# A four-column float32 product without use in front of eight runs of narrow float32r products

**Profiler page.** The page is one execution under the profiler, slowest core; times in us unless marked ns, Lnnn a source line. Parts: engine busy times, 40 slices in busy tenths (PEclk is TensorE's granted clock), DMA queues, the critical chain, the costliest instruction groups (busy, mean ns, idle before and its releaser), DMA issues.

```text
span 1186.7 us, 18987 instructions
## 1 busy us (share of the span) xinstructions
PE 1179.2 (99%) x7592; PEld 1043.9 (88%) x7592; DVE 862.0 (73%) x1213; ACT 677.7 (57%) x1036; POOL 65.5 (6%) x86
## 2 busy tenths in 40 slices
PE   9999999999999999999999999999999999999998
PEld 8888889969988888888888888998888899879996
DVE  7977766886887767787766677677776668666875
ACT  6766644547665555655554457566554545566463
POOL 1501000200010000000000022000000000000000
PEclk9999999999999999999999999999999999999999
DMA  8865656664656656656655553256655665536450
GB/s 305 305 195 180 194 176 204 210 174 137 202 189 187 190 173 195 202 172 212 192 173 173 190 177 125 74 194 193 192 184 178 194 215 173 185 125 184 144 171 35
DMA packets 65398, 215.85 MB, mean 182 GB/s; under 512 B 8352, under 2 KB 12064, under 8 KB 65184
## 3 DMA queue, kind: packets, MB, share of 16 engines
q1 hardware_dynamic: 62608, 210.64, 55.5%
q10 hardware_dynamic: 2704, 4.02, 1.0%
HBM read 212.70 MB, written 1.93 MB: 181 GB/s over the span
## 4 chain that ended last, share of the span: by engine, by line
PE 97%; DVE 1%; DMA 1%; ACT 0%; issue 0%; SPq 0%; POOL 0%; DVEq 0%; POOLq 0%
PE psum L509 96%; DMA raw<-in_slots 1%; PE psum L920 0%; DVE small L2308 0%; PE psum L1062 0%; ACT whi L1253 0%; PE psum L880 0%; PE psum L970 0%; PE psum L1011 0%; PE psum L1203 0%; PE psum L673 0%; DVE qkc L2678 0%; DVE wlo L1864 0%; PE psum L956 0%; ACT vn L1637 0%
## 5 line engine op out<-in xcount | busy, mean ns | idle before, releaser
L509 PE MATMUL psum<-x,whi 128*128 128x512 f32 (+1 forms) x2512 | 633.2, 343 | 0.2 <-DVE x L1935 0.2
L1864 DVE TENSOR_TENSOR wlo<-raw,whi 128x1024 fp32r<-128x1024 f32 (+2 forms) x402 | 474.2, 1191 | 162.1 <-ACT whi L1253 159.1
L1253 ACT CAST whi<-raw 128x1024 fp32r<-128x1024 f32 (+2 forms) x402 | 405.4, 1022 | 156.0 <-PE psum L509 151.2
L509 PE MATMUL psum<-x,wlo 128*128 128x256 f32 x1960 | 430.7, 279 | 0.0
L509 PEld LDWEIGHTS psum<-x,wlo 128*128 128x128 f32 x1960 | 366.7, 188 | 58.2 <-DVE wlo L1980 0.4
L509 PEld LDWEIGHTS psum<-x,whi 128*128 128x128 f32 x2512 | 382.1, 188 | 2.3 <-issue 1.2
L509 PE MATMUL psum<-g,whi 128*128 128x512 f32 x704 | 218.7, 392 | 0.0
L509 PEld LDWEIGHTS psum<-g,wlo 128*128 128x128 f32 x704 | 132.2, 188 | 29.5
L509 PE MATMUL psum<-whi,x 128*128 128x512 f32 (+1 forms) x512 | 140.6, 375 | 0.0
L509 PE MATMUL psum<-g,wlo 128*128 128x256 f32 x704 | 139.2, 279 | 0.0
L509 PEld LDWEIGHTS psum<-g,whi 128*128 128x128 f32 x704 | 106.8, 188 | 0.0
(11 more groups left out here) (317 smaller groups left out, 775.6 us busy)
## 6 DMA issues: line engine op xcount, KB each, us to landing
raw<-in_slots SPq DMA_DIRECT2D x371, 512.0 KB, 4.2
raw<-in_slots SPq DMA_DIRECT2D x16, 384.0 KB, 3.3
raw<-in_slots SPq DMA_DIRECT2D x16, 256.0 KB, 2.9
h<-conv_mem SPq DMA_DIRECT2D x8, 284.0 KB, 5.0
mkv<-in_mem ACTq DMA_DIRECT2D x1, 1024.0 KB, 12.4
memt<-in_mem_cols ACTq DMA_DIRECT2D x1, 1024.0 KB, 15.7
conv_mem<-hc SPq DMA_DIRECT2D x3, 288.0 KB, 2.2
h<-conv_mem SPq DMA_DIRECT2D x4, 142.0 KB, 2.9
```

Source lines behind the costliest of these rows:

```text
L509: return pe.matmul(o, l, r, start=start, stop=stop, skip_group_check=True)
L1253: act.copy(held(B.whi[:, i % SPLIT, :], *n), held(B.raw[:, i % RAW, :], *n)).then_inc(*s.hi.now(i))
L1864: dve.tensor_tensor(held(B.wlo[:, i % SPLIT, :], *n), held(B.raw[:, i % RAW, :], *n), held(B.whi[:, i % SPLIT, :], *n).bitcast(F32), ALU.s ...
```

**Starting point.**

| what | value |
|---|---|
| median of 3 runs | 1188.57 us (1187.46 to 1189.18) |
| profiled execution, span | 1186.7 us |
| TensorE busy (PE) | 1179.2 us, 99% of the span, 7592 products |
| TensorE weight loads (PEld) | 1043.9 us, 88%, 7592 loads |
| VectorE, ScalarE, GpSimd busy | 862.0, 677.7, 65.5 us |
| the chain of work that ended last | PE 97%, DVE 1%, DMA 1% |
| granted TensorE clock | 1.00 |

**Reference program.**

```python
u = hn @ a_w_in[layer]                                            # 1024 -> 1792
h = h + jnp.concatenate([primary, mem_out], axis=-1) @ w_o[layer] # 1024 -> 1024
...
proj = jnp.einsum('bsd,dn->bsn', h, w_in[l])                      # second block
...
merged = (jax.nn.sigmoid(ga) * jnp.einsum('bsw,wd->bsd', ya, w_a[l])
          + jax.nn.sigmoid(gb) * jnp.einsum('bsw,wd->bsd', yb, w_b[l]))
```

**Patch.** A helper `settle` issues one float32 product of the constant `ones` (128x128) with four of its columns into a bank of PSUM whose contents nobody reads afterwards (the run's own bank where that run starts afresh, else a free one). `pair` calls it in eight slots, after the wait for the rounded weights and before the first narrow product; nothing else is changed. Here `start` is the flag that opens an accumulation.

```diff
+SETTLE = {AIN + 12: 4, WO0: 0, WO1 + 1: 2, QK2: 2, QK2 + 3: 7, QK2 + 5: 7, AQK2 + 1: 7, WA2 + 2: 2}
...
+    def settle(b):
+
+        mm(bank[b][:, 0:4], ones[:], ones[:, 0:4], True, True)
+
     def pair(xi, k0, slot, b, ks, start, stop, gen=None):
 
         side(slot)
         h, l = weights(slot, len(ks), 256)
         pe.wait_ge(*s.hi.at(slot))
+        if slot in SETTLE:
+            settle(b if start else SETTLE[slot])
         for i, kc in enumerate(ks):
             k = kc % 4
```

**Forecast.** TensorE, busy for 99% of the span and 97% of the chain of waits, was taken as the bound. 1188.6 + 1.8 (eight added products) - 3.2 (three quarters of the 4.3 us prize) = 1187.2 us, within 1185.2 to 1190.7.

**Outcome.** The kernel needs nearly the same time, 0.17% more.

The changed kernel takes 1190.07 us in the median of 18 runs (1189.48 to 1191.28), against 1188.51 us (1187.05 to 1189.18) for the kernel before in the same measurement: 1.56 us more. The times of the kernel before lie in two clumps (1187.05 to 1187.87 us and 1188.46 to 1189.18 us), so the means differ by more than the medians: 1190.16 less 1188.17 us is 1.99 us, a ratio of 1.0017 with a 95% interval of 1.001 to 1.0024. The profiled execution has a span of 1189.6 us.

A forecast was written before the change was run, and what follows sets the result against it.

The forecast's parts named there:

- TensorE sets the end, so an added product costs its full issue: TensorE, busy for 99% of the span at a granted clock of 1.00: an added product costs its own time.
- One product costs 0.22 us, from two sums of the norm that take 0.45 us: Two four-column float32 products and one group take 0.80 us, less 0.353 us is 0.45 us; 1.8 us for eight.
- There are two paces, 0.340 and 0.353 us for a group of three narrow products: Fast after the first feed-forward stage, slow from `QK2` on; all 320 groups going from slow to fast would save 4.3 us.
- stays so: Behind two four-column float32 products six groups take 2.12 us, 0.353 us a group, and the pace remains slow.
- Three quarters of the groups will be converted, 3.2 us: Of the 4.3 us for all 320 groups behind the eight added products, three quarters counted on: 3.2 us saved.
- The strongest way to the other side: A four-column float32 product itself leaves a run slow, so only the price is left: 1190.4 us; no chance of its own.

**Why the prediction was wrong.**

The prediction forecast 1187.2 us, a small gain, within 1185.2 to 1190.7 us. Measured were 1190.07 us: inside the range, but 1.56 us more than the 1188.51 us before, a loss that is clear of the noise. The direction was wrong.

The main cause of the measured time is that each of the eight added float32 products costs 0.22 us on the engine that sets the end, 1.76 us in all, and that at six of the eight places nothing comes back for it. In a later measurement, in which the kernel before took 1187.75 us, the kernel with the six products alone took 1189.64 us, a ratio of 1.0013 to the kernel before (1.0005 to 1.0022); with the two others alone 1187.88 us, a ratio of 0.9999 (0.999 to 1.0009); with two products at each place 1192.24 us, 1.0033 (1.0021 to 1.0046).

- *TensorE sets the end, so an added product costs its full issue.* Right. It is 97% of the chain after the change as well, and the added 0.22 us at each place is still there at the end of the trace.
- *One product costs 0.22 us, from two sums of the norm that take 0.45 us.* Right: between the sums of the norm and the next narrow product stand 0.58 us instead of 0.36 us where a product was put between them, and with two products at each place the trace lost 0.45 us at every place.
- *There are two paces, 0.340 and 0.353 us for a group of three narrow products, and a run keeps the one it has; all 320 groups fast would be worth 4.3 us.* Right, as a size. Behind its first group every long run of narrow products (those with 256 moving columns) kept its pace to its end, and with six float32r products of another form in front five of the eight runs, 648 products, went at 113.3 ns instead of 117.8 ns for one product. They are not bound to be slow. That the slow pace behind the first sums of the norm "stays so" holds for 24 products only: the next 24, with the operands exchanged and no float32 product between, were at 113 ns after three.
- *Three quarters of the groups will be converted, 3.2 us.* This is the step that failed. It was a share without a row behind it: the prediction itself said that what puts a run into the fast pace is not seen, and both places where the trace showed a float32 product with four moving columns in front of narrow products had the pace of 0.353 us behind it. Faster than in the first trace of before were two runs of eight, 40 groups of 320, 0.53 us. And 24 of these 40 groups are not shown to be the product's doing: the products in front of that run were at the fast spacing already, 114 ns, where they were at 120 ns in the trace of before.
- *The strongest way to the other side: such a product is just what leaves a run slow, so that only the price is left, 1190.4 us.* This is nearly what happened; 1190.4 us less the 0.53 us of the two runs is 1189.9 us, and measured were 1190.07 us.

What stays open is what chooses the pace in the first place. It is not fixed by the order of the instructions: a run of 168 products, slow in both traces of the kernel before, went fast in a kernel that was the same up to there. The run of 72 products, which follows a feed-forward stage directly, had the pace of the feed-forward's products ahead of it in all seven traces with no, one or two float32 products between: three times fast with one, once fast and twice slow with none, once slow with two. As far as these traces go, its gain under the change was luck. What sets the pace of the feed-forward's last products was not looked into. The run of 48 products behind it follows two sums of the norm; with one added product it was fast in three executions of three, without one slow in three of three, with two slow once. Whether the product made that run fast was not settled. Its 16 groups are worth 0.21 us, as much as the product costs.

The span of the first trace misleads by itself: of its 2.9 us over the trace of before, 1.53 us were lost ahead of the first changed instruction, most of it in a wait of 1.3 us for the first activations, and the second trace of the changed kernel lost 0.33 us there. The timed median is the measure of the change.

**What to carry to other kernels.**

Where an engine is busy from end to end, an added instruction is a sure cost and whatever it is to bring must be shown by a row in which just that instruction stands in front of just such work; here the rows at hand showed the contrary, and a hoped-for share filled the gap. Read small differences of pace start to start, run by run, and in more than one execution, since a run may go either way with the same instructions. Before a faster stretch of products is credited to what was put in front of it, look whether the work ahead had that pace already. And before the difference of two spans is explained, lay the traces side by side and take off what was lost before the first changed instruction.

**What the runs showed of the hardware.**

A stream of float32r products of 256 columns, each with its own load of 128 columns of weights, has two paces at a granted clock of 1.00: 113.3 or 117.8 ns from start to start, nothing between them over a long run. Behind the first group the pace was kept to the end of the run in all eight traces, for up to 192 products, but for one stumble of 0.17 us. It can be taken over from float32r products ahead (120 ns apart ahead of products at 117.8 ns, 113 or 114 ns apart ahead of products at 113.3 ns, in fifteen cases of fifteen), and it changed without any float32 product where the operands changed places (at 213 us in the trace of before, from 118 to 113 ns). The Trainium skill, page "TensorE: Matmul & The Clock Gate", section "Back-to-back issue gap", gives 262 cycles for 256 columns as the gap of a product by itself, without a budget for the load (by estimate 109 ns at 2.4 GHz), and says that in a stream of loads and products both set the spacing. Both measured paces lie above that figure; how much of it is the loads no run here shows.

A float32 product with four moving columns stands in the trace as two loads and two matmuls and costs 0.22 us, as much as two narrow products of 256 columns. In a row of such products the records start 111 or 112 ns apart. The same section gives about 25 ns as the floor of the gap for up to 64 columns, and no figure for so narrow a product with its own load; the 0.11 us here are of that other case, and no run shows the products without their loads.
